# A hybrid decoder step: GLA's sample tokens moved between two prompt chunks, two heads to a product, the norm-factor spreads moved ahead of the rule, and one weight tile fetched earlier

### What does this kernel compute?

```
def step(S, inp):                       # one chunk; S [b, h, 64, 128]
    q_i, k_i, v_i, b_i = inp            # b_i: running sum of the log decay
    dec = exp(where(incl, b_i[:, None, :] - b_i[None, :, :], -inf))
    a = einsum('id,jd,ijd->ij', q_i, k_i, dec)
    o = (q_i * exp(b_i)) @ S + a @ v_i
    S = S * exp(b_last)[:, None] + (k_i * exp(b_last - b_i)).T @ v_i
```

### Which lines change?

The sample tokens are handled as step 3 of nine, between the third and the fourth prompt chunk. Their states lie two heads to a tile of 128 partitions (`S0[p]`), in a part of the Conformer's buffer that is written later. The queries of a pair are laid out with zeros for the other head (`pair_q`), so that one product serves two heads. The update multiplies keys spread by sequence (`kexp`, zero elsewhere) by the values of both heads, in eight steps with fill steps between them. The twelve `spread` units and the reciprocal before them come ahead of the first chunk. A pause gets one fill step fewer in three places. The product of z and the normed output now follows in the first `glu` unit. The gate weights of the first merge item are fetched during GLA, and the call that renews the semaphores between the two functions is gone.

```diff
 
-GLA_FILL = (6, 6, 1, 6, 6, 1, 2)
+GLA_FILL = (6, 5, 1, 6, 5, 1, 1)
...
+    kexp = [Area(k.work[:, 8 * T - 2 * SB * P:8 * T]).take(2, SB, P)[:, p] for p in range(2)]
...
-    head_q, head_f = carry_w.take(H, NS), carry_w.take(H, NS)
+    pair_q = carry_w.take(2, SB, 2, SL)
...
-    S0 = [k.gla[0:GDK, h, 0:SEQ].rearrange("p (b e) -> p b e", b=SB) for h in range(H)]
-    vexp = [x.rearrange("p a b -> p (a b)")[:, 0:SB * P] for x in (Kf[0], Kf[1], E[1][0], E[1][1])]
+    S0 = [Area(glu[:, 2:4, :].rearrange("p j t -> p (j t)")).take(2, SB, P)[:, p] for p in range(2)]
...
+    units += [("spread", h, c) for h in range(H) for c in three]
     first_units = len(units)
     units += [("z", m, c) for m in (2, 3) for c in three]
-    units += [("spread", h, c) for h in range(H) for c in three]
...
+        if i == GLA_SAMPLES:
+            for m in range(SB):
+                at = min(at + 2, len(steps))
+                points[i, m] = at
+            points[i, "end"] = at
     points[NC, "end"] = len(steps)
 
     def tokens(i):
-        return (C, LEVELS, C, slice(i * C, (i + 1) * C)) if i < NC else (NS, 2, SL, slice(SEQ, T))
+        c = i - (i > GLA_SAMPLES)
+        return (NS, 2, SL, slice(SEQ, T)) if i == GLA_SAMPLES else (C, LEVELS, C, slice(c * C, (c + 1) * C))
...
-            sp.wait_ge(L_filled, 4 * NC)
-            for h in range(H):
-                sp.dma_start(S0[h], a["state_gla"][0, :, h].rearrange("b d e -> d b e")).then_inc(s0_loaded[h], 16)
-            sp.wait_ge(S_drained, NC + 1)
+                if f == tile_of["sig", 1]:
+                    sp.wait_ge(by_dve, drains("glu", 0, 0))
+                    for h in range(H):
+                        r = slice(64 * (h % 2), 64 * (h % 2) + 64)
+                        sp.dma_start(S0[h // 2][r], a["state_gla"][0, :, h].rearrange("b d e -> d b e")).then_inc(s0_loaded, 16)
+                if f == tile_of["sig", 2]:
+                    sp.wait_ge(s0_renewed, SB)
+                    for h in range(H):
+                        r = slice(64 * (h % 2), 64 * (h % 2) + 64)
+                        sp.dma_start(a["sample_state_gla"][0, :, h].rearrange("b d e -> d b e"), S0[h // 2][r]).then_inc(s0_stored, 16)
+            sp.wait_ge(filled, order["gates", 1, NCH - 1] + 1)
+            sp.dma_start(merge_rings(k)[0][:, 0], win[:, :, COL["br"]:COL["br"] + P]).then_inc(gate_ahead, 16)
+            sp.wait_ge(S_drained, NC + 2)
             for h in range(H):
                 r = slice(64 * (h % 2), 64 * (h % 2) + 64)
                 sp.dma_start(a["prompt_state_gla"][0, 0, h], S[h // 2][r, h % 2, :]).then_inc(stored, 16)
-            for h in range(H):
-                sp.wait_ge(S_drained, NC + 1 + 2 * (h + 1))
-                sp.dma_start(a["sample_state_gla"][0, :, h].rearrange("b d e -> d b e"), S0[h]).then_inc(stored, 16)
-            sp.wait_ge(stored, 16 * 2 * H)
+            sp.wait_ge(s0_stored, 16 * H)
+            sp.wait_ge(stored, 16 * H)
+            sp.wait_ge(gate_ahead, 16)
...
                         pe.wait_ge(O_drained, i + 1)
+                        if i == GLA_SAMPLES + 1:
+                            pe.wait_ge(s0_renewed, SB)
...
+                if i == GLA_SAMPLES:
+                    outs = ps[:, B4, 0:H * NS].rearrange("p (h b l) -> p h b l", h=H, b=SB)
+                    pe.wait_ge(pair_q_ready, 1)
+                    pe.wait_ge(s0_loaded, 16 * H)
+                    for p in range(2):
+                        for b in range(SB):
+                            pe.matmul(outs[:, 2 * p:2 * p + 2, b, :], S0[p][:, b, :], pair_q[:, p, b], start=(p == 0 and b == 0), stop=False)
+                    for h in range(H):
+                        p, hh = divmod(h, 2)
+                        pe.wait_ge(at_ready, 4 * i + h + 1)
+                        ins = pe.matmul(ps[:, B4, h * NS:(h + 1) * NS], kdv[p][0:NS, 1 + hh, :], AT[h][0:NS, 0:NS],
+                                        start=False, stop=(h == H - 1))
+                    ins.then_inc(O_filled, 1)
+                    pe.wait_ge(S_drained, i + 1)
+                    for m in range(SB):
+                        p, half = divmod(m, 4)
+                        pe.wait_ge(kexp_ready, p + 1)
+                        if m == 1:
+                            pe.wait_ge(O_drained, i + 2)
+                        if m >= 2:
+                            pe.wait_ge(s0_renewed, m - 1)
+                        for b in range(2):
+                            ins = pe.matmul(ps[:, (B5, B4)[m % 2], b * 256:(b + 1) * 256], kexp[p][:, 2 * half + b, :],
+                                            kdv[p][:, 1:3, :].rearrange("p a b -> p (a b)"), start=True, stop=True)
+                        ins.then_inc(s0_filled, 1)
+                        fill(points[i, m])
+                    continue
...
-            pe.wait_ge(shifted, 1)
-            for h in range(H):
-                p, hh = divmod(h, 2)
-                pe.wait_ge(s0_loaded[h], 16)
-                pe.wait_ge(at_ready, 4 * NC + h + 1)
-                out = ps[:, B4, h * NS:(h + 1) * NS]
-                pe.matmul(out, kdv[p][0:NS, 1 + hh, :], AT[h][0:NS, 0:NS], start=True, stop=False)
-                for b in range(SB):
-                    ins = pe.matmul(out[:, b * SL:(b + 1) * SL], S0[h][:, b, :], head_q[0:GDK, h, b * SL:(b + 1) * SL],
-                                    start=False, stop=(b == SB - 1))
-            ins.then_inc(O_filled, 1)
-            fill(points[NC, "end"])
-            for m in range(2 * H):
-                h, half = divmod(m, 2)
-                p, hh = divmod(h, 2)
-                pe.wait_ge(S_drained, NC + m if m else NC + 1)
-                pe.wait_ge(vexp_ready, h + 1)
-                pe.matmul(ps[0:GDK, B5 if m % 2 else 0, :], kdv[p][:, 0, GDK * hh:GDK * hh + GDK],
-                          vexp[h][:, half * 512:(half + 1) * 512], start=True, stop=True).then_inc(S_filled, 1)
...
+            act.wait_ge(by_dve, drains("sum"))
+            act.activation(fac[0:8, :], fac[0:8, :], ACT.Sqrt).then_inc(rooted, 1)
             decays(0, 0)
...
+                if i == GLA_SAMPLES:
+                    act.wait_ge(kf_ready, 2 * i + 2)
+                    for p in range(2):
+                        for hh in range(2):
+                            r = slice(64 * hh, 64 * hh + 64)
+                            ins = act.activation(pair_q[r, p, :, hh, :], E[u][p][r, LEVELS, 0:NS].rearrange("p (b l) -> p b l", l=SL), ACT.Copy)
+                    ins.then_inc(pair_q_ready, 1)
...
-                if i == 0:
-                    act.wait_ge(by_dve, drains("sum"))
-                    act.activation(fac[0:8, :], fac[0:8, :], ACT.Sqrt).then_inc(rooted, 1)
...
+                if i == 0:
+                    g.wait_ge(by_dve, drains("spread", H - 1))
+                    for p in range(2):
+                        ins = g.memset(kexp[p], 0.0)
+                    ins.then_inc(kexp_zeroed, 1)
...
-                        if (y, c) == (H - 1, NCH - 1):
-                            v.wait_ge(by_dve, nth[u])
+                    else:
+                        if (y, c) == (0, 0):
+                            v.wait_ge(by_dve, drains("spread", H - 1))
                             v.wait_ge(by_act, drains("z", 3))
                             for h in range(H):
                                 ins = v.tensor_tensor(z[:, h, :], z[:, h, :], src[:, h, :], ALU.mult)
                             ins.then_inc(oa_done, 1)
                             v.wait_ge(oa_done, 1)
-                            st(v.memset(glu[:, :, 0:CFK], 0.0))
-                    else:
+                            st(v.memset(glu[:, 0:2, 0:CFK], 0.0))
+                        if (y, c) == (2, 0):
+                            v.wait_ge(s0_stored, 16 * H)
+                            st(v.memset(glu[:, 2:4, 0:CFK], 0.0))
                         v.wait_ge(by_act, nth[u - 1])
...
             v.wait_ge(bcum_done, 2)
             v.memset(S[0][:, :, :], 0.0)
+            v.memset(pair_q[:, :, :, :, :], 0.0)
...
-                if i == 0:
-                    v.wait_ge(rooted, 1)
-                    v.reciprocal(fac[0:8, :], fac[0:8, :]).then_inc(inverted, 1)
-                v.wait_ge(S_filled, i + 1)
+                if i == GLA_SAMPLES:
+                    v.wait_ge(kexp_zeroed, 1)
+                    for p in range(2):
+                        v.wait_ge(T_drained, 2 * i + p + 1)
+                        v.tensor_tensor(kexp[p][0:NS], bcast(kdv[p][0:NS, 0, :].unsqueeze(1), SB, P),
+                                        bcast(k.inseq[0:NS, :].unsqueeze(2), SB, P), ALU.mult).then_inc(kexp_ready, 1)
+                    for m in range(SB):
+                        p, half = divmod(m, 4)
+                        v.wait_ge(s0_filled, m + 1)
+                        for b in range(2):
+                            bb = 2 * half + b
+                            for hh in range(2):
+                                r = slice(64 * hh, 64 * hh + 64)
```

(68 more changed lines are left out.)

### What does the profiler show before the change?

How to read it: one execution, slowest core, us unless ns; L and a number is a source line. 1 busy time by engine, 2 the same in 40 slices (tenths; PEclk the granted TensorE clock), 3 DMA queues, 4 the chain that set the end, 5 groups by cost and what they waited for, 6 DMA issues and landing times. The chain is left out here.

```text
span 2907.9 us, 31449 instructions
## 1 busy us (share of the span) xinstructions
PE 2759.3 (95%) x10382; PEld 1626.1 (56%) x10383; DVE 1053.4 (36%) x1635; ACT 575.6 (20%) x1080; POOL 809.8 (28%) x992
## 2 busy tenths in 40 slices
PE   7997999999899899999999898999999999999996
PEld 4564888865566556666666566444444444444443
DVE  3333233334765478842111264322222212222224
ACT  3213333325343100011000130111111111111112
POOL 1000222102242000000000003555655555555543
PEclk8998999999999899999999999999999999999997
DMA  6520000021011211211301220688877788887874
GB/s 238 222 99 25 15 16 22 15 73 31 11 30 25 61 33 33 62 33 35 103 22 47 104 103 1 232 274 281 255 237 208 253 302 289 285 265 250 292 242 137
DMA packets 162802, 382.19 MB, mean 131 GB/s; under 512 B 24595, under 2 KB 111711, under 8 KB 134793
## 3 DMA queue, kind: packets, MB, share of 16 engines
q1 hardware_dynamic: 130449, 311.52, 30.1%
q0 software_dynamic: 32256, 69.33, 10.4%
HBM read 339.65 MB, written 72.94 MB: 142 GB/s over the span
## 5 line engine op out<-in xcount | busy, mean ns | idle before, releaser
L2538 PE MATMUL ps<-big 128*128 x1536 | 678.7, 595 | 6.2 <-SPq L2465 5.4
L2538 PEld LDWEIGHTS ps<-big 128*128 128x128 f32 x1536 | 285.5, 191 | 330.7 <-issue 330.7
L2490 POOL DMA_INDIRECT big<-u_rows,big x384 | 393.3, 1024 | 170.3 <-issue 89.6
L1727 PE MATMUL ps<-big 128*128 128x352 f32 x1152 | 346.9, 461 | 11.8 <-DMA big<-in_w_branch 11.8
L2548 PE MATMUL ps<-big 128*128 x768 | 345.3, 592 | 0.8 <-ACT big L2602 0.8
L2643 DVE SCALAR_TENSOR_TENSOR big<-big,ps 128x256 f32<-128x256 f32 x96 | 64.0, 667 | 652.5 <-ACT big L2592 611.4
L1727 PEld LDWEIGHTS ps<-big 128*128 128x128 f32 x1152 | 219.8, 191 | 135.6 <-DMA big<-in_w_branch 12.6
L2548 PEld LDWEIGHTS ps<-big 128*128 128x128 f32 x768 | 145.8, 190 | 184.3 <-issue 184.3
L846 PE MATMUL ps<-big 128*128 128x352 f32 x576 | 205.5, 463 | 2.0 <-DMA big<-in_w_in 1.9
L2506 POOL DMA_INDIRECT y_rows<-big x96 | 155.8, 1623 | 136.3 <-issue 80.4
L1286 PE MATMUL ps<-big 128*128 128x352 f32 x576 | 182.2, 466 | 5.4 <-DVE big L1501 2.7
(11 more groups left out here) (558 smaller groups left out, 3010.9 us busy)
## 6 DMA issues: line engine op xcount, KB each, us to landing
big<-in_exp_w_gate SPq DMA_DIRECT2D x64, 1024.0 KB
big<-in_exp_w_up SPq DMA_DIRECT2D x64, 1024.0 KB
big<-in_exp_w_down SPq DMA_DIRECT2D x64, 1024.0 KB
big<-in_ada_w SPq DMA_DIRECT2D x24, 1024.0 KB, 8.2
big<-in_w_in SPq DMA_DIRECT2D x48, 512.0 KB, 4.2
big<-in_w_in SPq DMA_DIRECT2D x6, 1024.0 KB, 5.3
big<-in_w_branch SPq DMA_DIRECT2D x24, 256.0 KB, 4.6
big<-u_rows,big POOLq DMA_INDIRECT x384
```

The lines of the kernel that those rows point to most:

```text
L1727: ins = pe.matmul(ps[:, c, 0:CW], ring_g[:, q % 2, j, :], k.hT[:, j, c * CW:(c + 1) * CW], start=(j == 0), stop=(j == KT - 1))
L2490: g.indirect_dma_start(out=x_rows[:, u, x * 256:(x + 1) * 256], out_offset=None, in_=u_quarters, in_offset=bass.IndirectOffsetOnAxis(idx_i ...
L2538: ins = pe.matmul(ps[:, 2 + u, :].rearrange("p (g f) -> p g f", f=FF), xT[:, u, j, :], gate_up[:, j], start=(j == 0), stop=(j == KT - 1))
```

### How long did it take before?

| | us |
|---|---|
| median of three runs | 2903.79 |
| lowest, highest | 2902.07, 2907.25 |
| the profiled execution's own time | 2909.69 |
| its span in the profile | 2907.9 |
| TensorE busy with products | 2759.3 (95%) |
| VectorE busy | 1053.4 (36%) |
| ScalarE busy | 575.6 (20%) |
| GpSimd busy | 809.8 (28%) |

### What happened to the run time?

Run time stayed within half a per cent, down by 0.16%.

| | before | after |
|---|---|---|
| median of 22 runs, us | 2904.05 | 2900.94 |
| lowest, highest | 2897.46, 2913.81 | 2894.53, 2904.64 |
| the profiled execution's own time | 2909.69 | 2898.27 |
| its span | 2907.9 | 2896.5 |

The ratio after to before is 0.9984, 95% interval 0.9977 to 0.9992: 2 to 7 us faster, where 17 us were forecast. The two profiled executions differ by 11 us; single executions of one kernel scatter by up to 16 us, so the medians decide the size, and the traces are used for where.

What follows compares the result with a forecast made beforehand. TensorE was taken to set the end, only its idle time and own work counting. Savings of 15 + 21 less 12, 5 and 3 gave 16, with a steadier clock 17 us: 2886 us, range 2877 to 2896.

Steps and rivals of the forecast that it cites:

- 15 + 21 - 12 - 5 - 3 = 16: Whole kernel: 15 us saved at the end, 21 in the middle, less 12, 5 and 3 us added; 16 us net.
- a steadier clock: Whole kernel, TensorE: a little more time gained, bringing the 16 us saved to 17 us.
- The end of GLA: Samples' old place before the merge: 37.2 us shrink, leaving 2.7 fill, 11.4 samples, 8 after the last product; 15 saved.
- The samples: Sample products, 22.8 us with waits at the end: two heads to a product halve them to about 11, inside the loop.
- The rival in which every update stalls by 3 us: Eight sample state updates stall the loop, shorter fill costs 2 us more per chunk: about 2,910 us; slower given 0.03.
- The interruptions in the middle: Between chunks: 11.8 us of spread waits, 2 for the reciprocal, about 7 of TensorE spread time go; 21 us saved.
- The start of the rule: Before the first chunk: TensorE waits for reciprocal, twelve spreads, first keys and queries; first level product 705.5 to 717.7, 12 us.
- The product with z: VectorE's 4.76 us of z products hold up a fill bank, conv branch products come earlier against the chunks: 5 us added.
- The shorter fill: Each half chunk: one fill step fewer hides less of the chain from turned keys to outputs; 2 to 4 us in all.

### Why was the prediction wrong: the lead was there at the merge and was lost to TensorE's clock behind it?

**The main cause.** The change makes the first half of the kernel 14.4 us shorter: ended after the merge of the branches, the kernel takes 1520.5 us with the change and 1534.9 without. Ended after the routing, it takes 1821.3 and 1825.0 us: 10.7 of the 14.4 us are gone by then, in code that the change does not touch. In that stretch TensorE pauses seven times for 2.5 to 5.0 us. Behind most of these pauses it is granted the lower of its two levels for a while (a clock of 0.50, 1.2 instead of 2.4 GHz), and these slow spells are longer, or fall onto more work, after the change. The traces of the whole kernels show the same waits, but for 0.6 us, and the same instructions, with 275.5 us of busy time at a mean clock of 0.92 after the change and 267.8 us at 0.95 before; behind three pauses of the same 3.26, 5.02 and 3.26 us, 16 products each take 6.82, 6.27 and 6.62 us after it and 5.28, 5.49 and 3.80 before.

An intervention shows that the slow clock behind the pauses is what takes the lead. With spare products that keep TensorE busy through most of the pauses, the mean clock of the stretch is 0.98 to 0.99 in both kernels, and the changed one takes 2891.1 us and the one before 2905.8: a difference of 14.7 us, as at the merge. The kernel before gained nothing by them. By an estimate from the busy times they remove 7 us of slow work there and 17 us in the changed kernel, and add some 5 us in both.

Why the spells are worse after the change is shown in part. With 1.8 us of spare products between the merge and the output projection, the changed kernel that ends after the routing needs 299.8 us from there on, as without them; with 3.7 us it needs 306.6. Had the delay only been added, it would have been 1.8 and 3.7 us more. So an early shift does change the cost of the pauses in the norm and the router. In the placement it does not: there the changed kernel takes 51.3 to 51.5 us in five traces that reach it between 1737.7 and 1744.4 us, and the kernel before 46.4 us in two that reach it at 1748.0 and 1752.5. Why the spells there are longer after the change stays open.

The Trainium skill, "TensorE: Matmul & The Clock Gate", section "What's actually happening", says that the gate looks at TensorE's activity in a rhythm of its own, which does not start anew with the kernel. That the shifts of 1.8 and 3.7 us change the cost of the pauses ahead of the placement agrees with it. The placement does not, and neither does the scatter: a rhythm wholly free of the kernel should scatter the repeated executions, and those of one kernel cut after the routing lie within 1.0 to 3.8 us of each other; what ties them is not known here.

**Point by point.**

- *The step that failed* is the sum itself, "15 + 21 - 12 - 5 - 3 = 16, and a little back from a steadier clock: 17 us": it carried a lead won in the first third to the end unchanged, and counted the clock as a gain. The lead was 14.4 us at the merge, and 10.7 us of it were lost behind the merge; in the traces of the two kernels cut after the routing, the slower clock makes 8.1 of 8.7 us of that loss.
- *What bounds the kernel*, TensorE, was right. The expert stage passes on what it gets: the lead is 3.7 us at the end of the routing and 3.1 us at the end of the kernel (interval 2 to 7).
- *The end of GLA.* The wait ahead of the merge was to shrink to 8 us with the stores and the end of the block; it measured 5.7 us, from the last state update at 957.8 us to 963.5. It was 11.8 us, for the weights, before. The prediction had 5 of these 11.8 us removed, which leaves 6.8, and put 8 into its sum.
- *The samples* were to cost 11 us inside the loop. The outputs took from 815.4 to 820.2 us, one wait 1.6, and the eight updates 0.9 us each between fill products, the first at half speed: about 14 us. The rival in which every update stalls by 3 us did not come about; the fill products between them covered all hand-overs but the first.
- *The interruptions in the middle* (11.8 us of waits for the spreads, 2 us behind the reciprocal) went away as said.
- *The start of the rule* was to move by 12 us to 717.7 us and went to 721.6. VectorE was taken to need 0.53 us for each spread; two took 1.53 us from start to start, 0.24 of it a wait for TensorE. TensorE also stood 3.8 us for ScalarE, which now computes the root and the first decays before it frees the fill banks, and the 16 fill products behind that pause took 6.7 us where the same 16 had taken 5.0.
- *The product with z* was to hold a fill bank for 5 us: 6.0 us at 792.6.
- *The shorter fill* was to cost 2 to 4 us in all. It cost nearly nothing: one wait of 0.3 us for the mask sums at the outputs.
- *The lead at the merge* came out near the 16 us of the sum partly by luck. In the two traces the first level product comes 16.1 us later, where 12 were forecast, and the merge 16.9 us earlier: 33 us were gained in between, where 15 + 21 - 5 - 3 = 28 were forecast. The two errors cancel.
- *The range*, 2877 to 2896 us, held only errors of these terms. A term for the stretch behind, where a lead can be given back, was missing.

### What carries over to other kernels?

A lead is worth at the end what the later stretches pass on. Where the bounding engine pauses often behind the change, and its rows show durations of two kinds for one form (459 and 820 ns for the router products), a small change of what runs ahead can cost or give back most of what it is worth: leave room for that in the range, and read how the lead runs along the kernel instead of comparing the ends. Two cuts of both kernels, at the end of a stage, tell where a lead is lost with a scatter of 1 to 4 us where the whole kernel has 10 to 16. And such pauses can be filled with spare products, as a test and at times as a remedy: the changed kernel gained 9.8 us by them, the one before nothing.

### What did the runs show of the hardware that was not expected?

- More work on the bounding engine can cost nothing. With three spare products (1.8 us) ahead of the output projection, the changed kernel ended after the routing took 299.8 us from there to its end, as without them; with six (3.7 us) it took 306.6.
- TensorE's clock fell behind pauses of 2.5 to 3.0 us that came in a row (2.99, 2.70, 0.32, 2.77 and 3.03 us within 40 us), and the same row of pauses cost more or less after a shift: the 48 router products in it took 17.3 us, and 16.0 us with the three spare products ahead, where they start 1.2 us later.
- Filling most pauses was worth 9.8 us to one kernel and nothing measurable to the other, although both have the same pauses. The kernel before had less slow work to win back: the 16 products behind each of three long pauses took 5.28, 5.49 and 3.80 us in it and 6.82, 6.27 and 6.62 us in the other. That this is luck of its timing is not shown; no delay was tried on the kernel before, and those tried on the changed one left these three groups as they were.
